# Three of four MLP down groups by seven half-size products each, in a two-layer network on one core

## The diff under test

The first three down groups of each MLP are computed by Strassen's scheme in Winograd's form. A pair of output tiles, the group's eight k tiles in two halves and the 512 positions in two halves make a 2 x 2 block product, done with seven block products of 4 k tiles x 256 columns instead of eight. The blocks are A11, S1, A12, S2, S4, S3 and A22 of the weights and B11, T1, B21, T2, B22, T3 and T4 of the activations. GpSimd forms the sums T1 to T4 and S1 to S4, the latter in two sets of buffers. Each block is split into hi and lo on its own, in halves of a unit, by ScalarE and VectorE. The seven partial results are added to `h` by VectorE in 31 additions of 256 columns per group. In the up tiles of these groups VectorE takes the positive part and scales, and ScalarE squares. The fourth group stays at eight tiles with eight k tiles each. The host reorders the rows of the down weights of the changed groups.

The core of the diff:

```diff
+        tf = arena[:, 4 * S:6 * S]
+        s1f, s2f, s4f = ([f_at(6 + n), f_at(14 + n)] for n in range(3))
...
+            def product(slot, b, bank, fresh, ready, read=None, combos=None):
+                (wh, wl), (of, count) = block_at(slot), ready
+                wait(pe, of, count)
+                if read is not None:
+                    wait(pe, quarter_read, read)
+                for kk in range(4):
+                    if combos is not None:
+                        wait(pe, combo_lo, combos + 5 * kk)
+                    a = kk * P
+                    m = mm3(banks[bank][:, 0:QUARTER], (wh[:, a:a + P], wl[:, a:a + P]), tuple(combo(kk, b)),
+                            fresh and kk == 0, kk == 3, False)
+                m.then_inc(products_done, 1)
+                at.pe = at.pe + 1
+            def down_seven(g):
+                u, made, rd = at.u, g * 20, g * 31
+                product(0, B11, 4, True, (block_lo, made + nth_a11(0)), combos=made + 1)
+                product(2, T1, 6, True, (block_lo, made + nth_s1(0)), combos=made + 2)
+                product(3, B21, 7, True, (block_lo, made + nth_a12(0)), combos=made + 3)
+                product(5, T2, 4, False, (block_lo, made + nth_s2(0)), rd + 1, combos=made + 4)
+                product(6, B22, 6, False, (lo_ready, u + 1), rd + 2)
+                for n in range(1, 4):
+                    x, x_old, seen = 4 + n % 2, 5 - n % 2, rd + (7 * n - 2)
+                    if n == 1:
+                        product(0, B11, x, True, (lo_ready, u + 2))
+                        wait(pe, combo_lo, made + 20)
+                    else:
+                        product(0, B11, x, True, (block_lo, made + nth_a11(n)), seen - 2)
+                    product(S3_SLOT[n - 1], T3, x_old, False, (block_lo, made + nth_s3(n - 1)), seen - 1)
+                    product(2, T1, 6, True, (block_lo, made + nth_s1(n)), seen)
+                    product(3, B21, 7, True, (block_lo, made + nth_a12(n)))
+                    product(A22_SLOT[n - 1], T4, x_old, False, (block_lo, made + 6) if n == 1 else (lo_ready, u + 2 * n),
+                            seen + 2)
+                    product(5, T2, x, False, (block_lo, made + nth_s2(n)))
+                    product(6, B22, 6, False, (lo_ready, u + (2 * n + 1)), seen + 3)
+                product(S3_SLOT[3], T3, 4, True, (block_lo, made + nth_s3(3)), rd + 24)
+                product(A22_SLOT[3], T4, 7, True, (lo_ready, u + 8))
+                at.u = at.u + 8
...
-            def mlp_up(base):
+            def combo_his(kk, b, n, of, count):
+                hi, _ = combo(kk, b, n)
+                wait(act, of, count)
+                act.activation(hi, combo_f(b, n), ACT.Copy).then_inc(combo_hi, 1)
+            def block_his(slot, src, freed, of, count, done=block_hi):
+                wait(act, of, count)
+                wait(act, products_done, freed)
+                act.activation(block_at(slot)[0], src, ACT.Copy).then_inc(done, 1)
...
+            def mlp_up(g):
+                u, sums, lows = at.u + 8, g * 16, g * 20
+                for j in range(KT):
+                    kk = j // 2
+                    if j < 5:
+                        split()
+                    elif j == 5:
+                        block_his(0, weights(u, 0, 0), at.pe, *landed(u))
+                        block_his(S3_SLOT[0], weights(u, 1, 0), at.pe, block_sum, sums + 3)
+                    elif j == 6:
+                        block_his(2, s1f[0], at.pe, block_sum, sums + 1)
+                        block_his(3, weights(u, 0, 1), at.pe, *landed(u))
+                    else:
+                        block_his(5, s2f[0], at.pe, block_sum, sums + 2)
+                        block_his(A22_SLOT[0], weights(u, 1, 1), at.pe, *landed(u + 1))
+                    at.step()
+                    if j % 2 == 0:
+                        if kk:
+                            combo_his(kk - 1, T3, 2, combo_sum, sums + 4 * kk)
+                    else:
+                        combo_his(kk, T1, 1, combo_sum, sums + (4 * kk + 1))
+                    wait(act, tile_read, at.t)
+                    wait(act, combo_sum, sums + (4 * kk - 1 + j % 2))
+                    wait(act, combo_lo, lows + (5 * kk - 4 + 2 * (j % 2)))
+                    act.activation(uf[j % 2], zf[j % 2], ACT.Square).then_inc(u_ready, 1)
+                    if j % 2 == 0:
+                        combo_his(kk, B11, 1, u_ready, g * 8 + (j + 1))
+                    else:
+                        combo_his(kk, B21, 2, u_ready, g * 8 + (j + 1))
+                        combo_his(kk, T2, 1, combo_sum, sums + (4 * kk + 2))
...
+            def down_seven(g):
+                u, p, sums = at.u, at.pe, g * 16
...
+                block_his(6, s4f[0], p, block_sum, sums + 4, hi_ready)
+                next_a11(1, p + 1)
+                next_s1(1, p + 2)
+                combo_his(3, T3, 2, combo_sum, sums + 16)
+                next_a12(1, p + 3)
+                next_s2(1, p + 4)
+                for n in range(1, 4):
+                    e = p + (7 * n - 2)
+                    block_his(6, s4f[n % 2], e, block_sum, sums + (4 * n + 4), hi_ready)
+                    block_his(S3_SLOT[n], weights(u + 2 * n, 1, 0), p + (0, 10, 21)[n - 1], block_sum, sums + (4 * n + 3))
+                    block_his(A22_SLOT[n], weights(u + 2 * n, 1, 1), p + (7, 14, 24)[n - 1], *landed(u + (2 * n + 1)),
+                              hi_ready)
+                    if n < 3:
+                        next_a11(n + 1, e + 1)
+                        next_s1(n + 1, e + 3)
+                        next_a12(n + 1, e + 4)
+                        next_s2(n + 1, e + 6)
+                at.u, at.pe = at.u + 8, at.pe + 28
+                split(0, p + 20)
+                split(1, p + 23)
+                split(2, p + 27)
...
+            def combo_los(g, kk, b, n, nth):
+                hi, lo = combo(kk, b, n)
+                wait(dve, combo_hi, g * 20 + (5 * kk + nth))
+                dve.tensor_tensor(lo, combo_f(b, n), f32(hi), ALU.subtract).then_inc(combo_lo, 1)
+            def block_los(slot, src, of, count, done=block_lo):
+                hi, lo = block_at(slot)
+                wait(dve, of, count)
+                dve.tensor_tensor(lo, src, f32(hi), ALU.subtract).then_inc(done, 1)
+            def mlp_up(g):
+                u, made = at.u + 8, g * 20
+                for j in range(KT):
+                    kk = j // 2
+                    if j < 5:
+                        split()
+                    elif j == 5:
+                        block_los(0, weights(u, 0, 0), block_hi, made + nth_a11(0))
+                        block_los(S3_SLOT[0], weights(u, 1, 0), block_hi, made + nth_s3(0))
+                    elif j == 6:
+                        block_los(2, s1f[0], block_hi, made + nth_s1(0))
+                        block_los(3, weights(u, 0, 1), block_hi, made + nth_a12(0))
+                    else:
+                        block_los(5, s2f[0], block_hi, made + nth_s2(0))
+                        block_los(A22_SLOT[0], weights(u, 1, 1), block_hi, made + 6)
+                    at.step()
+                    wait(dve, products_done, at.pe)
+                    wait(dve, u_ready, g * 8 + (j - 1))
+                    dve.scalar_tensor_tensor(zf[j % 2], banks[(at.t - 1) % 2][:, :], 0.0, rbc[:, :], ALU.max, ALU.mult)\
+                        .then_inc(tile_read, 1)
+                    if j % 2 == 0:
+                        if kk:
+                            combo_los(g, kk - 1, T3, 2, 5)
+                        combo_los(g, kk, B11, 1, 1)
+                    else:
+                        combo_los(g, kk, T1, 1, 2)
+                        combo_los(g, kk, B21, 2, 3)
+                        combo_los(g, kk, T2, 1, 4)
+            def down_seven(g):
+                u, p, made, rd = at.u, at.pe, g * 20, g * 31
+                def add(bank, j, half, done, behind=None):
+                    wait(dve, products_done, p + done)
+                    if behind is not None:
+                        wait(dve, quarter_read, rd + behind)
+                    part = h[:, j, half * QUARTER:(half + 1) * QUARTER]
+                    dve.tensor_tensor(part, banks[bank][:, 0:QUARTER], part, ALU.add).then_inc(quarter_read, 1)
+                def a11(n):
+                    if n == 1:
+                        block_los(0, weights(u + 2, 0, 0), hi_ready, u + 2, lo_ready)
+                    else:
+                        block_los(0, weights(u + 2 * n, 0, 0), block_hi, made + nth_a11(n))
+                def s1(n):
+                    block_los(2, s1f[n % 2], block_hi, made + nth_s1(n))
+                def a12(n):
+                    block_los(3, weights(u + 2 * n, 0, 1), block_hi, made + nth_a12(n))
+                def s2(n):
+                    block_los(5, s2f[n % 2], block_hi, made + nth_s2(n))
+                def s3(n):
```

(207 more changed lines are left out.)

6 lines of the change are left out of this document (removed).

## The program it belongs to

```python
def _sqrelu_mlp(h, w1, w2):          # w1 1024 x 4096, w2 4096 x 1024
    u = jax.nn.relu(h @ w1)
    return (u * u) @ w2
...
for i in range(DEPTH):               # DEPTH = 2
    h = h + mixer_i(_rmsnorm(h, mix_norm_g[i]))
    h = h + _sqrelu_mlp(_rmsnorm(h, mlp_norm_g[i]), mlp_w1[i], mlp_w2[i])
```

## Where the time went without the edit

| what | value |
|---|---|
| time, median of 3 (range) | 2152.09 us (2152.0 to 2152.99) |
| time of the profiled execution | 2150.84 us |
| its span in the profile | 2149.2 us |
| mean granted TensorE clock | 0.998 |
| busy: TensorE matmul / weight load | 2111.7 us (98%) / 1749.3 us (81%) |
| busy: VectorE / ScalarE / GpSimd | 1237.6 us (58%) / 847.6 us (39%) / 294.5 us (14%) |
| chain that ended last, TensorE's share | 90% |
| one split of a unit on VectorE, median of 354 | 1.226 us |
| window 653 to 697 us (down tiles): VectorE / ScalarE / GpSimd busy | 16.40 / 8.50 / 1.05 us of 44 |
| window 697 to 741 us (up tiles): VectorE / ScalarE / GpSimd busy | 26.32 / 12.67 / 0.00 us of 44 |

### One profiled run, no edit

One profiled execution on the slowest core, in us unless ns is written; L12 is line 12 of the kernel. 1 busy time (PEld: TensorE's weight loads), 2 busy tenths in 40 slices (PEclk: granted clock), 3 DMA queues, 4 the chain that ended last, 5 costly groups with the idle time before them and its releaser, 6 DMA issues.

```text
span 2149.2 us, 27349 instructions
## 1 busy us (share of the span) xinstructions
PE 2111.7 (98%) x9798; PEld 1749.3 (81%) x9798; DVE 1237.6 (58%) x1837; ACT 847.6 (39%) x1363; POOL 294.5 (14%) x330
## 2 busy tenths in 40 slices
PE   8999999999999999999999999999999999999998
PEld 6888888788888888777888888877888888888887
DVE  6464554663454553887645445557765456656674
ACT  4433343432222344776322222447662234433342
POOL 3223132300000011443100000302310010000001
PEclk9999999999999999999999999999999999999999
DMA  5232323233333232222233232321223322333332
GB/s 191 74 98 74 98 64 98 70 115 111 117 101 117 89 103 89 89 74 73 93 99 98 88 103 93 104 84 55 74 78 104 90 96 89 112 104 117 98 97 70
DMA packets 58530, 203.53 MB, mean 95 GB/s; under 512 B 6937, under 2 KB 9129, under 8 KB 58448
## 3 DMA queue, kind: packets, MB, share of 16 engines
q1 hardware_dynamic: 54304, 189.82, 28.1%
q0 software_dynamic: 3712, 11.95, 1.7%
q10 hardware_dynamic: 432, 0.66, 0.1%
HBM read 200.27 MB, written 6.06 MB: 96 GB/s over the span
## 4 chain that ended last, share of the span: by engine, by line
PE 90%; DVE 4%; ACT 4%; issue 1%; POOL 0%; DMA 0%; DVEq 0%; ACTq 0%; POOLq 0%
PE bank L520 29%; PE bank L521 28%; PE bank L522 28%; PE bank L755 1%; DVE w_lo L1535 1%; ACT arena L1245 1%; ACT arena_r L1264 1%; ACT w_hi L1055 1%; PE bank L770 1%; PE bank L768 1%; PE bank L734 0%; ACT arena_r L1258 0%; DVE arena L1789 0%; DVE h L1585 0%; POOL arena L2274 0%
## 5 line engine op out<-in xcount | busy, mean ns | idle before, releaser
L1535 DVE TENSOR_TENSOR w_lo<-raw,w_hi 128x1024 fp32r<-128x1024 f32 x354 | 462.4, 1308 | 272.4 <-ACT w_hi L1055 272.1
L520 PE MATMUL bank<-x_hi,w_hi 128*128 128x512 f32 x1552 | 613.7, 395 | 1.4 <-issue 0.7
L522 PE MATMUL bank<-x_hi,w_lo 128*128 128x512 f32 x1552 | 604.5, 390 | 0.0
L521 PE MATMUL bank<-x_lo,w_hi 128*128 128x512 f32 x1552 | 604.1, 389 | 0.0
L1055 ACT ACTIVATE w_hi<-raw 128x1024 fp32r<-128x1024 f32 x354 | 371.2, 1052 | 386.2 <-PE bank L522 385.1
L520 PE MATMUL bank<-arena_r,w_hi 128*128 128x512 f32 (+1 forms) x1040 | 400.1, 385 | 6.0 <-DVE h L1585 2.7
L522 PE MATMUL bank<-arena_r,w_lo 128*128 128x512 f32 (+1 forms) x1040 | 398.0, 383 | 0.0
L521 PE MATMUL bank<-arena_r,w_hi 128*128 128x512 f32 (+1 forms) x1040 | 397.9, 383 | 0.0
L520 PEld LDWEIGHTS bank<-x_hi,w_hi 128*128 128x128 f32 x1552 | 291.5, 188 | 64.2 <-issue 4.2
L521 PEld LDWEIGHTS bank<-x_lo,w_hi 128*128 128x128 f32 x1552 | 291.6, 188 | 61.7 <-issue 3.1
L522 PEld LDWEIGHTS bank<-x_hi,w_lo 128*128 128x128 f32 x1552 | 291.3, 188 | 61.3
(11 more groups left out here) (230 smaller groups left out, 1989.4 us busy)
## 6 DMA issues: line engine op xcount, KB each, us to landing
raw<-in_stream SPq DMA_DIRECT2D x354, 512.0 KB, 3.5
arena<-in_rel_pad POOLq DMA_DIRECT2D x16, 256.0 KB, 3.2
bias_strips<-bias_strip_once POOLq DMA_DIRECT2D x12, 320.0 KB, 4.2
out_t<-h SPq DMA_DIRECT2D x8, 256.0 KB, 2.2
h<-in_x_t SPq DMA_DIRECT2D x6, 256.0 KB, 8.4
arena<-in_c_decay POOLq DMA_DIRECT2D x4, 256.0 KB, 2.9
arena<-bias_strips POOLq DMA_DIRECT2D x4, 256.0 KB, 4.3
arena<-bias_strips POOLq DMA_DIRECT2D x8, 128.0 KB, 2.4
```

The costliest lines, as they stand in the source:

```text
L520: pe.matmul(dst, lh, rh, start=start, stop=False, **kw)
L521: pe.matmul(dst, lh, rl, start=False, stop=False, **kw)
L522: return pe.matmul(dst, ll, rh, start=False, stop=stop, **kw)
L1535: dve.tensor_tensor(w_lo[:, s, :], raw[:, s, :], f32(w_hi[:, s, :]), ALU.subtract).then_inc(lo_ready, 1)
```

## Measured

The edit hardly moved the run time (+0.4%).

The kernel became slower: 2160.28 us, the median of 5 executions (2157.65 to 2165.92), against 2152.09 us before; ratio 1.004, 95% interval 1.0025 to 1.0056. The profiled execution took 2157.65 us, its span is 2156.0 us.

What follows compares the result with a forecast made beforehand. TensorE was taken to bound both changed stretches: 19.5 us less matmul pitch over six groups gave 2132.5 us, and 8 us of added waits led to 2141 us, between 2131 and 2160 us.

Steps and rivals of the forecast that it cites:

- The saving on TensorE: Down groups: 336 narrow matmuls take 40.3 us instead of 43.6 us, 3.3 us less per group, 19.5 us for six.
- the sum of the waits: Joints and order of adds in the down groups: TensorE waits 1 to 2 us per group, 8 us in all.
- The slowing itself: Down stretch: some 13 us of GpSimd overlap, 0.6 us lost for each, bring VectorE from 33 to about 40 us.
- The named way to the other side: VectorE and GpSimd take turns: 5 to 6 us more per down stretch, near 2170 us; slower by over 0.2% had 0.22.

## Looking back

### Why the prediction was wrong

**What decided the time.** GpSimd's new weight sums slowed the subtractions of VectorE beside them, from 0.68 us alone to 1.47 us on average, so VectorE came late to every joint between up and down tiles, and TensorE waited there. VectorE read the last up tile 2.9 to 3.2 us after TensorE had begun the down group, and the fourth of the 28 products began 5.1 to 5.3 us behind that reading. With the weight sums cut to 8 of 512 columns, and plain weights split in the place of S1, S2 and S4, VectorE read the tile 0.2 to 0.3 us after the start of the group, and the kernel, which so leaves out a part of the work of GpSimd alone, took 2139.6 us against 2160.28 us with the whole sums, and 2152.09 us without the change.

**It was the slowing, and not a sum that came too late.** Ahead of that reading, in the first changed group, VectorE was busy for 10.4 us without a pause. With all sums made in full, but those of the second tile pair moved behind the joint, the same nine instructions took 6.9 us and the tile was read 0.2 to 0.3 us after the start in every group, though that run gave no time back: its weight sums slowed VectorE a few products later. With the weight sums cut and GpSimd loaded instead by sums of a constant that no engine reads, the kernel took 2156.46 us and the subtractions beside the load took 1.15 us instead of 0.68. That time is not the slowing alone, for GpSimd's T1 sums came late behind the load, and the lower clock cost 7 us of the profiled execution.

**The saving on TensorE was right.** The prediction put 336 matmuls of 256 columns at 0.120 us against 192 of 512 columns at 0.227 us, 3.3 us less per group. The pitch within the products was 0.12 us, and with the weight sums cut to 8 columns, where most of the waits vanished, a group took 41.5 to 41.6 us, 1.2 to 1.3 us above the 40.3 us predicted without a wait.

**The step that failed** was the sum of the waits: "Products stand about seven apart between uses of a weight buffer (10 us), which hides most of the jitter; I expect 1 to 2 us per group of waits", 8 us in all. Measured were 4.0 to 5.4 us per group, 27.6 us. The seven products hold for weight buffers in the middle of a group, and there TensorE hardly waited. They do not hold at the joint, where the last up tile becomes a remainder, by way of VectorE and ScalarE (and GpSimd for T2), within two to three products of 1.4 us. The load of VectorE in the up stretch ahead of the joint was not costed at all: the first blocks of the down group are split there, beside GpSimd's sums, and VectorE was busy 9.71 of the last 11 us and so had no lead; with the sums cut to 8 columns it was busy 7.46 us, with as many instructions, and read the last up tile 2.7 us earlier.

**The slowing itself was seen, and put in the wrong place.** From one sum beside one split (1.48 instead of 1.23 us) the prediction took 0.6 us lost per microsecond of overlap and VectorE at 40 us of the 40 us of a down stretch; it was 38.9 us busy of 44.6. The average nearly fits, and it says nothing about the joint. The named way to the other side, VectorE and GpSimd taking turns with 5 to 6 us more per down stretch, had the mechanism. It looked for the loss along the whole stretch, and only the joint showed it; its 2170 us were too high. That the upper end of the range, 2160 us, lies within 0.3 us of the median is luck: nothing in the sum leads there.

**The order of VectorE's queue was a second, smaller part.** With the first addition to `h` moved ahead of three subtractions the kernel took 2153.71 us, 6.6 us less; the wait for T1's remainder stayed at 1.5 to 1.8 us and a wait of about 1.1 us appeared one product later. With the sums of the second tile pair moved behind the joint instead, it took 2159.12 us: the waits moved with the load, to the seventh product.

**The clock was not in the sum.** Two groups of the profiled execution lost about 1 us each at the 1.2 GHz level behind the waits. Over the five executions the mean granted clock was 0.997 in the two fastest (2157.65 and 2159.18 us) and 0.993 in the slowest (2165.92 us), so part of their spread probably comes from there; no trace of the slowest shows it.

**What stays open:** the sums of a constant brought back some 60% of the lengthening of the subtractions and of the waits (the clock left out); how much of those waits came from the late T1 sums is not shown, nor why the real sums lengthened the subtractions more.

### What to carry to other kernels

Work given to an idle engine is free only if it does not slow the engine that feeds the critical one; cost it as longer instructions of the neighbour (here those with both operands in SBUF), and look for the place where that neighbour has the shortest lead, which is a change of stage and not the mean of a stretch. A scheme that saves an eighth of the arithmetic saved 7.5% of the pitch time here, 3.3 us per group, and one late reader at each joint was enough to lose it. In a queue that works in order, put what frees a bank ahead of work that is needed later.

### What the runs showed that had not been expected

- A VectorE subtraction of 512 columns took 0.67 to 0.69 us alone and up to 1.78 us beside GpSimd's sums, and GpSimd's sums of 512 columns 1.57 to 1.68 us on average instead of 1.3; VectorE's additions from PSUM stayed at 0.406 to 0.426 us throughout.
- After two waits of 1.5 and 1.9 us within about 4 us, TensorE's granted clock fell to the 1.2 GHz level in two groups of six and stayed at 2.4 GHz in the others, with nearly the same waits; with GpSimd loaded by sums of a constant in place of the weight sums it fell in five of six.
- GpSimd's 96 added sums in the kernel before cost nothing: each set began just as VectorE finished a split, and the splits that a sum overlapped by 0.2 us or more rose only from 44 to 59 of 354.
